# Causal latent attention: the multiplication by the reciprocal moves from VectorE to ScalarE

**Trace summary.** The page is one execution under the profiler, slowest core; times in us unless marked ns, Lnnn a source line. Parts: engine busy times, 40 slices in busy tenths (PEclk is TensorE's granted clock), DMA queues, the critical chain, the costliest instruction groups (busy, mean ns, idle before and its releaser), DMA issues.

```text
span 1769.3 us, 20751 instructions
## 1 busy us (share of the span) xinstructions
PE 1683.5 (95%) x7816; PEld 1260.4 (71%) x7816; DVE 872.1 (49%) x1420; ACT 579.2 (33%) x952; POOL 541.7 (31%) x228
## 2 busy tenths in 40 slices
PE   6999889999999999999998999999989979999996
PEld 4887658887888888887875768888767755556553
DVE  4338576125644466435666754342323554343335
ACT  4116554324322244334424233342333331121112
POOL 3431216731444446732431214464324300000000
PEclk8999999999999999999999999999989989999998
DMA  4221213521232223421220113243213449888871
GB/s 161 95 72 48 72 48 115 172 96 58 92 95 96 95 84 123 163 83 40 93 84 24 60 49 95 96 131 107 84 36 99 165 183 364 323 344 336 340 287 49
DMA packets 50627, 228.08 MB, mean 129 GB/s; under 512 B 6000, under 2 KB 6896, under 8 KB 45936
## 3 DMA queue, kind: packets, MB, share of 16 engines
q1 hardware_dynamic: 48816, 222.08, 35.8%
q10 hardware_dynamic: 1728, 4.87, 0.8%
HBM read 224.82 MB, written 2.10 MB: 128 GB/s over the span
## 4 chain that ended last, share of the span: by engine, by line
PE 90%; DVE 6%; ACT 2%; issue 1%; DMA 0%; ACTq 0%; DVEq 0%; SPq 0%
PE G L1617 72%; PE O L1617 6%; PE S L1617 5%; PE TR L1617 4%; PE TR L1723 1%; DVE mx L973 1%; DVE mx L978 1%; PE G L2156 0%; DVE arena L993 0%; DVE sq L993 0%; ACT arena L545 0%; DVE S L971 0%; DVE U L1608 0%; DVE yb_lo L1004 0%; DMA X<-in_x_in_dram 0%
## 5 line engine op out<-in xcount | busy, mean ns | idle before, releaser
L484 POOL TENSOR_TENSOR lo_ring<-w_ring,hi_ring 128x1024 fp32r<-128x1024 f32 x222 | 541.3, 2439 | 880.8 <-ACT hi_ring L503 880.5
L503 ACT ACTIVATE hi_ring<-w_ring 128x1024 fp32r<-128x1024 f32 x222 | 234.7, 1059 | 687.9 <-PE G L1617 685.7
L1617 PE MATMUL G<-xa_hi,hi_ring 128*128 128x512 f32 x928 | 378.9, 408 | 19.7 <-POOL lo_ring L484 12.3
L1617 PE MATMUL G<-xa_hi,lo_ring 128*128 128x512 f32 x928 | 369.1, 398 | 0.0
L1617 PE MATMUL G<-xa_lo,hi_ring 128*128 128x512 f32 x928 | 369.0, 398 | 0.0
L1617 PEld LDWEIGHTS G<-xa_hi,hi_ring 128*128 128x128 f32 x928 | 176.5, 190 | 64.2 <-issue 14.1
L1617 PEld LDWEIGHTS G<-xa_lo,hi_ring 128*128 128x128 f32 x928 | 176.6, 190 | 42.1 <-issue 1.9
L1617 PEld LDWEIGHTS G<-xa_hi,lo_ring 128*128 128x128 f32 x928 | 176.1, 190 | 42.1
L1617 PE MATMUL G<-yb_hi,hi_ring 128*128 128x512 f32 x388 | 154.1, 397 | 0.0
L1617 PE MATMUL G<-yb_hi,lo_ring 128*128 128x512 f32 x388 | 151.9, 391 | 0.0
L1617 PE MATMUL G<-yb_lo,hi_ring 128*128 128x512 f32 x388 | 151.8, 391 | 0.0
(11 more groups left out here) (300 smaller groups left out, 2674.3 us busy)
## 6 DMA issues: line engine op xcount, KB each, us to landing
w_ring<-in_stream_dram SPq DMA_DIRECT2D x222, 512.0 KB, 3.4
arena<-in_w_gu_dram SPq DMA_DIRECT2D x16, 2048.0 KB, 8.1
ex_rings<-in_w_dn_dram SPq DMA_DIRECT2D x40, 512.0 KB, 13.2
ex_low<-in_w_gu_dram SPq DMA_DIRECT2D x8, 2048.0 KB, 12.4
ex_rings<-in_w_gu_dram SPq DMA_DIRECT2D x8, 2048.0 KB, 12.5
arena<-in_w_dn_dram SPq DMA_DIRECT2D x16, 512.0 KB, 11.6
sq<-in_w_dn_dram SPq DMA_DIRECT2D x8, 512.0 KB, 15.1
X<-in_x_in_dram SPq DMA_DIRECT2D x8, 256.0 KB, 5.7
```

What stands on the lines that cost most here:

```text
L484: nc.gpsimd.tensor_tensor(lo_ring[:, s, :], w_ring[:, s, :], hi_ring[:, s, :], ALU.subtract).then_inc(low, 1)
L503: nc.scalar.activation(hi_ring[:, m % RING, :], w_ring[:, m % RING, :], ACT.Copy).then_inc(high, 1)
L1617: return nc.tensor.matmul(*args, **kw)
```

**Old kernel.**

| what | value |
|---|---|
| median of the runs | 1772.3 us |
| profiled execution, its own time | 1771.13 us |
| its span in the profile | 1769.3 us |
| TensorE busy in the span | 1683.5 us, 95% |
| VectorE busy | 872.1 us, 49% |
| ScalarE busy | 579.2 us, 33% |
| chain that ended last | TensorE 90%, VectorE 6%, ScalarE 2% |
| first half's units, 932.0 to 969.5 us | TensorE 30.70, VectorE 26.14, ScalarE 20.30 us busy |
| second half's units, 1002.2 to 1039.2 us | TensorE 30.20, VectorE 26.32, ScalarE 19.08 us busy |

**Computes.**

```python
def one_block(args):
    qn, qr, i = args
    s = (jnp.einsum('bqhd,bkhd->bhqk', qn, k_nope)
         + jnp.einsum('bqhr,bkr->bhqk', qr, k_rope)).astype(jnp.float32) * scale
    q_idx = i * Q_BLOCK + jnp.arange(Q_BLOCK)
    s = jnp.where(k_idx[None, :] <= q_idx[:, None], s, NEG_INF_2)
    p = jax.nn.softmax(s, axis=-1).astype(v.dtype)
    return jnp.einsum('bhqk,bkhd->bqhd', p, v)
```

**Modification.** In this attention stage VectorE only takes the reciprocal and signals it on a new semaphore. ScalarE multiplies the probabilities by it, with an activation of the function Copy and the reciprocal as its scale per row. Unit `u + 1` is multiplied behind the copy of `u` and the exponential of `u + 3`. The other attention stages keep VectorE's `normalise`.

```diff
+        s_rcp = sem("score_reciprocal")
...
                 def one(u):
                     exps(base + u, 1, P * (u % TT + 1), 192 ** -0.5, mP)
 
+                def normalised(u):
+                    act.wait_ge(s_rcp, u + 1)
+                    part = prob(mP, base + u, 0, P * (u % TT + 1))
+                    nc.scalar.activation(part, part, ACT.Copy, scale=rcp[:, at(base + u), 0:1]).then_inc(s_norm, 1)
+
                 for u in range(3):
                     one(16 * half + u)
+                normalised(16 * half)
                 for u in range(16 * half, 16 * half + 16):
                     t = u % TT
                     copy_t(base + u, mPT[:, 0:t + 1, t * P:(t + 1) * P], P * (t + 1), True)
                     if u + 3 < 16 * half + 16:
                         one(u + 3)
+                    if u + 1 < 16 * half + 16:
+                        normalised(u + 1)
                     if t == TT - 1:
                         j = u // TT
                         high_of((o_full, OB["mla"] + j + 1), O[:, :], yb_hi[:, j, :])
...
+            def inverse(u):
+                dve.wait_ge(s_exp, u + 1)
+                nc.vector.reciprocal(rcp[:, at(u), 0:1], den[:, at(u), 0:1]).then_inc(s_rcp, 1)
...
                 for u in range(3):
                     top(16 * half + u)
+                inverse(base + 16 * half)
                 for u in range(16 * half, 16 * half + 16):
-                    normalise(base + u, 1, P * (u % TT + 1), mP)
+                    if u + 1 < 16 * half + 16:
+                        inverse(base + u + 1)
                     if u + 3 < 16 * half + 16:
                         top(u + 3)
```

**Forecast.** TensorE's chain, throttled by hand-offs, was taken as the bound. Per half, steady heads 2.8, last 0.7 and first 0.9 us, against a 0.8 us earlier start, gave 3.6; 7.2 us in all, so 1779.5 us, range 1775 to 1784.

**After the run.** Run time went up by 0.73%.

The changed kernel took 1784.92 us (median of four runs, 1783.9 to 1786.07) against 1772.07 us for the kernel before (four runs, measured beside it). The ratio is 1.0073, with a 95% interval of 1.0056 to 1.0091: the changed kernel is slower by 12.85 us, between 10 and 16. The profiled execution took 1786.07 us, with a span of 1784.3 us against 1769.3 before.

What follows compares the result with a forecast made beforehand.

Steps and rivals of the forecast that it cites:

- Main cause: Attention steps: each becomes one serial loop of transposes, copy, exponential, multiplication, next transposes; 7.2 us slower in all, slower 0.84.
- Steady heads: Two such heads in each half: three steps grow from 4.43 to 5.7 us, about 1.4 us longer a head.
- My own terms: Three steps of a steady head: transposes 1.2, copies 1.14, exponentials 1.52, multiplications 1.47, output copy about 0.4 us.
- The last head of a half: Final head of each half, with no more exponentials to issue: about 0.7 us longer.
- First heads: Start of each half: about 0.9 us longer without the output copy, against first transposes freed about 0.8 us earlier.
- The way to the other side: Attention steps don't grow, through ScalarE overlap and earlier VectorE maxima; only the start's gain stays, about 1770.5 us; faster 0.06.

**Why the prediction was wrong.**

The forecast was 1779.5 us with a range of 1775 to 1784, a loss of 7.2 us. Measured were 1784.92 us and a loss of 12.85. The direction and the main mechanism were right; the loss of the last heads was put far too low, and the fall of TensorE's clock was left out. The attention works through two halves of four heads, each head of four units of 128, 256, 384 and 512 columns. The forecast added up a first head, two steady heads and a last head for each half.

**Main cause, as forecast.** The multiplication stood behind the copy of the unit before and an exponential in ScalarE's queue, so transposes, copy, exponential and multiplication ran one after the other. With that one instruction moved ahead of the copy, on the same engine, the kernel took 1768.01 us, less than the 1770.9 us of the kernel before measured beside it. With the work left on VectorE but made to wait for the same two ScalarE instructions it took 1794.91 us. With the multiplication left on VectorE and 32 unneeded instructions of the same widths added to ScalarE it took 1772.25 us, between nothing and 3.5 us more. So the order costs the time, not ScalarE's load. The multiplication's length sets how much: one column wide, in the same place, the kernel took 1774.74 us.

**Steady heads: mis-sized a little.** These are the second and third head of a half. I forecast that each gets 1.4 us longer; it was 1.66 where the clock stayed up, 1.0 us more for the four. My own terms gave less than I wrote: 5.7 us for the three steps from the first unit's transposes to the fourth's, against 4.43 before, is 1.3 us and not 1.4. The steps took 6.03 us. The term that was off is the multiplication, priced as a copy: it took 0.717 us at 512 columns and 0.397 at 128 where a copy took 0.597 and 0.273, or 0.36 us more in the three steps. "ScalarE: Activation LUTs" of the Trainium skill, section "What ACT_TABLE_LOAD costs", gives 186 ns plus 0.833 ns a column, and about 93 ns more for each scale or bias that is read from memory. That makes 0.706 us at 512 columns, an estimate from that page, and the trace's 0.717 is near it. The copy has a constant scale, and the multiplication one per row.

**The last head of a half: the step that failed most.** I forecast that it gets 0.7 us longer, less than a steady head, because it has no more exponentials to issue. The trace shows one left, that of its own fourth unit at 970.69 us, but that is not the main error. The loss was 2.43 and 2.39 us, together 3.4 us more than forecast. The changed kernel's timeline there, first half (L1738 transposes, L546 copies of transposed probabilities, L715 multiplications):

```profile
971.92 0.44 PE L1738 MATMUL TR<-ident,arena 128*128 128x128 f32 x2 [1.81 <-ACT arena L715]
972.40 0.38 ACT L546 ACTIVATE arena<-TR 128x256 f32<-128x256 f32 x1 [0.53 <-PE TR L1738]
972.68 0.61 ACT L715 ACTIVATE sq<-sq,rcp 128x384 f32<-128x384 f32 x1
973.34 0.90 PE L1738 MATMUL TR<-ident,sq 128*128 128x128 f32 x3 [0.98 <-ACT sq L715]
974.28 0.49 ACT L546 ACTIVATE arena<-TR 128x384 f32<-128x384 f32 x1 [0.99 <-PE TR L1738]
974.66 0.71 ACT L715 ACTIVATE sq<-sq,rcp 128x512 f32<-128x512 f32 x1
975.43 1.12 PE L1738 MATMUL TR<-ident,sq 128*128 128x128 f32 x4 [1.19 <-ACT sq L715]
```

The two multiplications have nothing ahead of them but copies that wait for TensorE, and they are still serial. The kernel before at the same place (L993 multiplications, L1723 transposes):

```profile
965.93 0.42 DVE L993 TENSOR_SCALAR sq<-sq,rcp 128x384 f32<-128x384 f32 x1
...
966.40 0.55 PE L1723 MATMUL TR<-ident,sq 128*128 128x128 f32 x3 [0.59 <-DVE sq L993]
966.46 0.49 DVE L993 TENSOR_SCALAR sq<-sq,rcp 128x512 f32<-128x512 f32 x1
```

VectorE did both back to back, and the second was done by 966.95 us while TensorE was still at the third unit's transposes: with no maxima left VectorE was quick, and the last head needed 6.96 us instead of the steady 8.74. I subtracted exponentials from the new loop, but did not ask how fast the old head was there. The steps between transposes, and to the values, went from 1.11, 0.99, 1.22 and 1.65 us to 2.08, 1.42, 2.09 and 1.80. A part of it is the clock: the three transposes of a third unit took 0.55 us at the upper level and 0.90 here, the four of a fourth unit 0.63 and 1.12. By these lengths, in both halves and both kernels, I estimate about 1.0 us of the 3.4 as the lower clock's, and the rest as the order's.

**First heads: right in kind.** I forecast 0.9 us of loss against 0.8 of gain, 0.1 net for each half; it was 0.40 and 0.23. The gain is there: VectorE's first multiplication had taken 1.87 us, ScalarE's took 0.40, and the first transposes began 5.39 us after the first scores instead of 6.19, and 4.93 instead of 6.19 in the second half. So the gain was 0.80 and 1.26 us, and the loss behind it 1.20 and 1.49.

**TensorE's clock: put at nothing.** The forecast had no term for it. The granted clock fell to half, the level of 1.2 GHz, for longer in the changed kernel. Its windows in the first half (us, busy of PE, PEld, DVE, ACT, POOL, then granted clock, DMA share, GB/s):

```profile
950.00:955.00 5.00, 4.54 (x14) 2.77 (x15) 1.10 (x6) 2.79 (x8) 0.00 (x0) 0.69 0.01 3
...
970.00:975.00 5.00, 1.45 (x6) 0.71 (x5) 0.86 (x2) 3.44 (x9) 0.00 (x0) 0.74 0.00 0
975.00:980.00 5.00, 3.88 (x8) 2.15 (x9) 0.00 (x0) 0.97 (x2) 0.00 (x0) 0.50 0.00 0
```

From 980 to 985 us it was still 0.74. The kernel before had one such stretch in each half, shorter; here that of its first half, and from 975 us on its clock was 1.00:

```profile
965.00:970.00 5.00, 2.65 (x10) 1.61 (x11) 1.74 (x5) 2.33 (x7) 0.00 (x0) 0.78 0.00 0
970.00:975.00 5.00, 5.00 (x12) 3.15 (x11) 0.42 (x1) 0.60 (x1) 0.00 (x0) 0.54 0.00 0
```

The dip near 952 us made one steady head 11.52 us long where its neighbours took 10.40, 1.1 us. In the second half the clock was still low through the last values and cost 0.5 us there. I didn't forecast these 1.6 us, nor the clock's share in the last heads. TensorE waits more in the longer loop, and the clock is low more in it; this is read from two traces, and no run isolated it. The four terms (1.0, 3.4, 0.4 and 1.6) added to the forecast 7.2 give 13.6, against 13.8 us in the account of the two traces; between the medians it is 12.85.

**The way to the other side** was ScalarE overlapping its instructions better and VectorE delivering maxima earlier, with only the start's gain left: about 1770.5 us as I wrote, 1770.7 by the forecast's own 0.8 us for each half. It did not come about: ScalarE's adjacent instructions overlap by only about 0.1 us (the read of a sum ran to 1020.30 us, and the multiplication behind it began at 1020.19), and ScalarE had waited for maxima for only 1.7 us in the whole stage before.

**What to carry to other kernels.**

An engine that works through its queue in order makes everything behind a waiting instruction wait too. So ask of moved work not only whether the new engine has time, but which instruction stands ahead of it and what that one waits for. Work whose inputs have long been ready belongs ahead of the instruction that waits for the bottleneck engine. And price the ends of a loop by what they took before, not by subtracting from the steady step: the old loop may be quickest just there.

**What the hardware showed that was not expected.**

- The granted clock fell in the middle of a steady loop, at about 952 us: in the five microseconds before, TensorE had been busy for 3.64 of 5.00, and it had been 4.24 of 5.00 in the same window of the kernel before, where the clock stayed at its upper level. The second half, with the same loop, had no dip in its steady heads, though TensorE was busy for only 3.18 of 5.00 us from 1025 and again from 1035 us. What set the dip off stays open.
- A ScalarE multiplication of one column took 0.28 to 0.30 us, so narrow work has this price in a serial loop.
- The first multiplication on VectorE took 1.87 us instead of 0.29. It ran from 936.02 to 937.89 us, beside two GpSimd instructions of 4.66 us together that were done at 937.80:

```profile
933.14 4.66 POOL L484 TENSOR_TENSOR lo_ring<-w_ring,hi_ring 128x1024 fp32r<-128x1024 f32 x2 [8.09 <-ACT hi_ring L503]
```

In the second half it took 2.15 us and ended at 1008.13, again 0.09 us behind GpSimd's end at 1008.04. "SBUF — State Buffer" of the Trainium skill, section "Who interferes with whom", says that a VectorE instruction in a two-port mode contends with GpSimd for a shared pair of ports, and that the one issued first gets the pair for the whole instruction. The times of both halves agree; which mode the multiplication ran in, no row shows. On ScalarE the same multiplication took 0.40 us beside GpSimd's work.
